# Ten pairs of feed-forward steps as seven block products, and the join of the banks ahead of two plain steps

## Chip, cores and metric

The kernel runs on one core of one Trainium2 chip. The metric is the device time of one execution in microseconds (us); lower is better. Engines are named as the profile names them: PE is TensorE's matmul, PEld its weight load, DVE is VectorE, ACT is ScalarE, POOL is GpSimd, SP is SyncE, which issues most transfers.

## The reference, cut to what matters

The reference is a stack of two transformer blocks on 256 tokens of width 1024. Eight of its stages are feed-forward layers of the same size (hidden width 2816 = 22 x 128). Four stand in the first block and four in the second, with mixers (pooling, latent attention, a hybrid of attention and convolution, gated linear attention) between them:

```python
def swiglu(u, wg, wu, wd):
    return (jax.nn.silu(u @ wg) * (u @ wu)) @ wd

h = h + 0.5 * swiglu(rmsnorm(h, g), wg, wu, wd)     # first block, 4 times
f = swiglu_2(rms_norm(h, g[0]), w_in, w_out)        # second block, 4 times
h = h + 0.5 * rms_norm(f, g[1])
```

All is in float32. The kernel keeps that accuracy by splitting each operand into a rounded high part and the rest, a low part, and by making three matmuls of each product: high x high, high x low, low x high.

## The kernel before

**Stages.** `STAGES` lists 14 stages: ffn0, pool, ffn1, kv, ffn2, mla, ffn3, final, ffn4, hyb, ffn5, ffn6, gla, ffn7. Each engine runs a program of its own, written out by hand in its own block (`@block.sync`, `@block.scalar`, `@block.vector`, `@block.tensor`, and one for GpSimd), and the engines meet on semaphores. So the order of the work on each engine is the order of the lines, and nothing is moved by a scheduler. A stage's function has the same name on every engine (`ffn`, `pooling`, ...).

**A feed-forward step.** A step is one of the 22 tiles of 128 hidden channels. `gate_up(f, p)` on PE makes gate and up of step f, 48 matmuls of 128x256, from one 1 MB tile of weights, `A`, that SP loads into `rawA`, ACT rounds into `hiA` (`split_A`, line 697) and DVE completes with `loA` (line 1313). ACT then takes the bank out (`evict`, line 852), DVE multiplies the gate by the root (`rooted`, 1458; where `late` is set), ACT applies silu (862), and DVE makes the product (`product`, 1469).

**The down part.** The product of a step (256 tokens x 128 channels, two blocks of tokens) goes times a 128x1024 weight tile `B` (two halves of 512 columns) into the four banks of `Y`, one for each block of tokens and half of the columns. Two ways stand in the kernel:

- A pair of steps as **seven block products** (`PAIRS` of them): the two steps and the two halves make a 2x2 by 2x2 product, written with seven instead of eight block products. DVE makes the sums of weights (`outer_sums` 1492, `third_sum` 1499, `fourth_sum` 1505) and of products (1512, 1515, 1518) that it needs, ACT and DVE split them (ACT 810, 816, 822, 824; DVE 1478, 1524, 1530, 1533). PE runs `first_sums` (three products) behind one `gate_up` and `last_sums` (four products) behind the next. The seven sums are gathered over all pairs in seven banks: `X` 0 to 2 and `Y` 0 to 3. The loop over pairs (`Fori(2, PAIRS)` on PE) is the same for each.
- A **plain step**: 4 halves (`down_half`, one for each block of tokens and half of the columns), each of three matmuls of 128x512; in the last of the four the third matmul is cut into two of 256. `left(m)` runs the four halves of plain step m. With `PAIRS = 9` there are `ROWS_LEFT = 4` plain steps. Their weights and products are split by `left_weights` (ACT 834), `left_weights_low` (DVE 1541), `left_product` (ACT 840) and `left_product_low` (DVE 1548). `left_tile` places the weights of plain steps 0 and 3 in `raw_halves`, and those of 1 and 2 in `sum_hi`/`sum_lo`, which the seven products use until their last matmul.

**The join.** Once the last pair's products are done (`all_sums_psum`), the seven banks are brought together in the four of `Y`: ACT copies two banks (`joint_copy`, 844), DVE adds bank 0 (1613, which needs `first_sums` alone), then makes six operations of 128x512 in a chain (1618, 1620, 1621, 1625, 1627, 1628). The one on line 1625 completes bank 1, 1627 bank 2 and 1628 bank 3. `left(0)` on PE waits in front of each of its halves for the bank it adds to:

```python
                        for half in range(2):
                            if m == 0:
                                pe.wait_ge(bank_joined, 4 * s["ffn"] + 2 * t + half + 1)
                            ins = down_half(m, t, half)
```

**The end of a stage.** The last halves raise `y_part`, once for each bank. On it wait, in the first block, `plain` (DVE 1379), which adds the result to `h`; in the second block the squares of `norm_out` (ACT 720), GpSimd's power (POOL 584, 570), and `update`'s `weighted` (DVE 1396) and `add` (DVE 1403). Between the last halves PE may start the next stage's transposes (`following`). `keep_busy` runs transposes (line 2075) whose result nobody reads, where PE would wait.

**SP's queue.** `pair_loads(j)` asks for two `A` tiles and, after the sums of weights of the pair before, for two `B` tiles. `load_A(n)` waits until DVE has split tile n-2, `load_B(n)` until DVE has completed tile n-2 of `B`, and all wait in one queue.

**One more place.** In ffn0, GpSimd multiplies the raw `A` tile of the pooling stage (tile 22) by a row of gains (`weigh_pooling`, POOL 564), as soon as it has landed.

Of the kernel before, what the change touches and what calls it, by code (L numbers as in the profile page):

```python
# [20 lines left out]
NF = F // P  # L21
# [3 lines left out]
CONV_W, CONV_TILES = 31, 4  # L25
PE_TAPS = (0, 3, 3, 3)
POOL_REACH = P + 16
PAIRS = 9
ROWS_LEFT = NF - 2 * PAIRS
GLA_HEADS, GLA_DV = 4, 256  # L30
LEVELS = 7
# [74 lines left out]
def build(nc, wa, wb, x, cols_in, rows_in, ident_in, trig_in, pool_in, penal_in, sb_in, gla_in, gate_in, taps_in,  # L106
# [8 lines left out]
    with ctx:  # L115
# [175 lines left out]
        b_hi, b_lo, b_free = sem("b_hi"), sem("b_lo"), sem("b_free")  # L291
# [171 lines left out]
        @block.sync  # L463
        def _(sp):
            asked = set()

            def load_A(n, p, first=False):

                if n in asked or n >= NA:
                    return  # L470
                asked.add(n)
                if not first:
                    sp.wait_ge(a_lo, n - 1)
                sp.dma_start(rawA[p][:, :], wa[n]).then_inc(a_loaded[p], 16)

            def load_B(n, p, first=False):
                if not first:
                    sp.wait_ge(b_lo, n - 1)
                sp.dma_start(rawB[p], wb[n]).then_inc(b_loaded[p], 16)

            sp.dma_start(ident[:, :], ident_in).then_inc(ident_loaded, 16)
            sp.dma_start(cols[:, 0:KD], cols_in[:, 0:KD]).then_inc(gain_loaded, 16)
            for t in range(TT):
                sp.dma_start(h[:, t, :], x[t]).then_inc(x_loaded[t], 16)

            sp.dma_start(rawA[0][:, 0:512], wa[0][:, 0:512]).then_inc(head_loaded[0], 16)
            sp.dma_start(rawA[0][:, 512:D], wa[0][:, 512:D]).then_inc(head_loaded[1], 16)
            sp.dma_start(rawA[0][:, D:2 * D], wa[0][:, D:2 * D]).then_inc(a_loaded[0], 16)
            for s in plan:
                a, b = s["a"], s["b"]  # L490
                if s["kind"] == "ffn":
                    pairs = PAIRS * s["ffn"]
                    if a:
                        load_A(a, a % 2)
                    load_A(a + 1, (a + 1) % 2, first=not a)
                    load_B(b, b % 2, first=not a)
                    if not a:
                        sp.dma_start(cols[:, KD:NCOL], cols_in[:, KD:NCOL]).then_inc(const_loaded, 16)
                    load_B(b + 1, (b + 1) % 2, first=not a)
                    load_A(a + 2, a % 2)  # L500

                    def pair_loads(j):
                        load_A(a + 1 + 2 * j, (a + 1) % 2)
                        load_A(a + 2 + 2 * j, a % 2)
                        sp.wait_ge(w_sum_done, pairs + j)
                        sp.wait_ge(b_lo, b + 2 * j)
                        for p in range(2):
                            sp.dma_start(rawB[(b + p) % 2], wb[b + p + 2 * j]).then_inc(b_loaded[(b + p) % 2], 16)

                    for j in range(1, PAIRS + 1):  # L510
                        pair_loads(j)
                    load_A(a + NF - 1, (a + NF - 1) % 2)
                    load_B(b + NF - 2, b % 2)
                    load_A(a + NF, a % 2)
                    load_A(a + NF + 1, (a + 1) % 2)
                    load_B(b + NF - 1, (b + 1) % 2)
                elif s["kind"] == "mla":
                    load_A(a, a % 2)
                    for g in range(4):
                        load_A(a + 1 + g, (a + 1 + g) % 2)  # L520
                        load_B(b + g, (b + g) % 2)
                    for n in range(a + 5, a + 13):
                        load_A(n, n % 2)
                elif s["kind"] == "gla":
                    for n in range(a, a + 16):
                        load_A(n, n % 2)
                        if n == a:
                            load_B(b, b % 2)
                else:
                    for n in range(a, a + A_TILES[s["kind"]]):  # L530
                        load_A(n, n % 2)
            sp.wait_ge(h_done, 4 * (total["update"] - 1) + 2)
            sp.dma_start(out[0], h[:, 0, :]).then_inc(out_done, 16)
            for half in range(2):
                sp.wait_ge(h_done, 4 * (total["update"] - 1) + 3 + half)
                sp.dma_start(out[1][:, HALF[half]], h[:, 1, HALF[half]]).then_inc(out_done, 16)
            sp.wait_ge(out_done, 48)
# [140 lines left out]
        def _(act):  # L678
# [90 lines left out]
            def ffn(s):  # L769
# [147 lines left out]
                joint_copy(X[:, 0, :], 0)  # L917
                evict(f + 1, 1)
                silu(f + 1, 1)
                split_A(a + f + 3, (a + 1) % 2)  # L920
                act.wait_ge(all_sums_psum, pairs + PAIRS)
                joint_copy(Y[:, 3, :], 1536)
                left_product(1)
                left_weights(1)
                left_weights(2)
                evict(f + 2, 0)
                split_A(a + f + 4, a % 2)
                silu(f + 2, 0)
                left_product(2)
                left_weights(3)  # L930
                evict(f + 3, 1)
                silu(f + 3, 1)
                left_product(3)
                split_A(a + f + 5, (a + 1) % 2)
                if a == 0:
                    act.wait_ge(const_loaded, 16)
                if s["second"]:
# [349 lines left out]
        def _(dve):  # L1287
# [130 lines left out]
            def ffn(s):  # L1418
# [194 lines left out]
                nc.vector.tensor_tensor(Y[:, 0, :], Y[:, 0, :], sums[:, 0:512], ALU.add).then_inc(bank_joined, 1)  # L1613
                rooted(f + 1, 1)
                product(f + 1, 1)
                split_A(a + f + 3, (a + 1) % 2)
                dve.wait_ge(all_sums_psum, pairs + PAIRS)
                nc.vector.tensor_tensor(sums[:, 512:1024], X[:, 1, :], sums[:, 0:512], ALU.add).then_inc(joint_chain, 1)
                dve.wait_ge(joint_chain, 3 * s["ffn"] + 1)
# [8 lines left out]
                nc.vector.tensor_tensor(Y[:, 3, :], Y[:, 3, :], sums[:, 1024:1536], ALU.subtract).then_inc(bank_joined, 1)  # L1628
                left_product_low(1)
                left_weights_low(1)  # L1630
                rooted(f + 2, 0)
                product(f + 2, 0)
                left_weights_low(2)
                left_product_low(2)
                split_A(a + f + 4, a % 2)
                left_weights_low(3)
                rooted(f + 3, 1)
                product(f + 3, 1)
                left_product_low(3)
                update(s, 0.5)  # L1640

            def pooling(s):
# [398 lines left out]
        def _(pe):  # L2041
# [184 lines left out]
            def ffn(s):  # L2226
# [160 lines left out]
                first_sums(PAIRS - 1, last=True)  # L2387
                gate_up(f + 1, 1)
                last_sums(PAIRS - 1, last=True)
                gate_up(f + 2, 0)  # L2390
                left(0)
                gate_up(f + 3, 1)
                left(1)
                pe.wait_ge(b_lo, b + NF - 1)
                pe.wait_ge(prod_lo, ROWS_LEFT * s["ffn"] + 3)
                for half in range(2):
                    down_half(2, 0, half)
                down_half(2, 1, 0)
                pe.wait_ge(b_lo, b + NF)
                pe.wait_ge(prod_lo, ROWS_LEFT * s["ffn"] + 4)  # L2400
                for half in range(2):
                    down_half(3, 0, half, last=True).then_inc(y_part, 1)
                down_half(3, 1, 0, last=True).then_inc(y_part, 1)
                down_half(2, 1, 1).then_inc(b_free, 1)
                following(s)
                down_half(3, 1, 1, last=True).then_inc(y_part, 1)
                owed.append(b_free)

            def pooling(s):
# [706 lines left out]
```

## Time and profile before

| what | value |
|---|---|
| time, median of 3 runs | 1855.37 us (1854.82 to 1855.79) |
| the profiled execution's own time | 1855.3 us |
| its span, first to last instruction | 1853.4 us |
| PE busy | 1823.8 us, 98% of the span |
| PE's weight loads busy | 1702.7 us, 92% |
| DVE busy | 1568.9 us, 85% |
| ACT busy | 1148.2 us, 62% |
| POOL busy | 77.7 us, 4% |
| matmuls | 13244 |
| chain that ended last | PE 88%, DVE 7%, ACT 3% |

The span is the time between the first and the last instruction; the 1.9 us by which the execution's own time is longer lie around it. Busy times of PE are those of modelled ends, with matmuls that overlap, so the pace of PE is read from the starts of its instructions. The chain that ended last is followed back from the last instruction, each time to what released it.

### The profile page before, as it was taken

The numbers are of one execution on the slowest core, as the hardware profiler recorded it, in microseconds if no ns is written. First come the engines' busy times: TensorE is split into PE (matmuls) and PEld (weight loads), VectorE is DVE, ScalarE is ACT, GpSimd is POOL, SyncE is SP. The second block draws the span as 40 slices with busy tenths as digits, with TensorE's granted clock in tenths as the row PEclk, the third lists the DMA queues.
The fourth block names the chain that finished last, engine by engine and source line by source line (L and its number), as shares of the span: only waits on it lengthen the run. The fifth ranks groups of instructions, "written<-read, shape, count | busy, mean of one in ns | idle before, by whom it ended". The sixth has DMA issues, their size and how long they took to land.

```text
span 1853.4 us, 33830 instructions
## 1 busy us (share of the span) xinstructions
PE 1823.8 (98%) x13244; PEld 1702.7 (92%) x13244; DVE 1568.9 (85%) x1996; ACT 1148.2 (62%) x1478; POOL 77.7 (4%) x101
## 2 busy tenths in 40 slices
PE   8999999999999999999999999999999999999998
PEld 8999999999998889999999998899999998889997
DVE  7998899889886749997999799899889985879996
ACT  6665666666666637665666657666666656456664
POOL 1000100000000000000100000100010002010000
PEclk9999999999999999999999999999999999999999
DMA  7655465555553146555655443565545563345553
GB/s 273 216 196 200 164 217 196 190 182 204 204 196 144 48 149 215 205 204 182 216 204 198 145 146 117 194 242 203 202 169 207 199 214 122 119 149 183 207 195 107
DMA packets 61592, 339.18 MB, mean 183 GB/s; under 512 B 6976, under 2 KB 7360, under 8 KB 33088
## 3 DMA queue, kind: packets, MB, share of 16 engines
q1 hardware_dynamic: 59472, 330.00, 51.0%
q0 software_dynamic: 2032, 7.96, 1.2%
q8 instruction: 60, 0.98, 0.2%
q14 instruction: 28, 0.23, 0.0%
HBM read 336.89 MB, written 1.05 MB: 182 GB/s over the span
## 4 chain that ended last, share of the span: by engine, by line
PE 88%; DVE 7%; ACT 3%; issue 2%; DMA 1%; POOL 1%; DVEq 0%; SPq 0%; POOLq 0%; ACTq 0%
PE X L2051 60%; PE Y L2051 26%; DVE loA L1313 2%; DVE arena L1669 1%; DMA rawA<-in_wa 1%; ACT hiA L697 1%; DVE ol L1478 1%; PE X L2092 1%; ACT arena L1011 0%; DVE xs L1396 0%; DVE h L1403 0%; DVE arena L1834 0%; DVE arena L1771 0%; DVE xl L1353 0%; PE X L2075 0%
## 5 line engine op out<-in xcount | busy, mean ns | idle before, releaser
L2051 PE MATMUL X<-xh,hiA 128*128 128x256 f32 x2464 | 680.3, 278 | 6.0 <-DVE loA L1313 3.9
L2051 PE MATMUL X<-xl,hiA 128*128 128x256 f32 x2464 | 678.0, 277 | 0.0
L2051 PE MATMUL X<-xh,loA 128*128 128x256 f32 x2464 | 669.4, 277 | 0.0
L1313 DVE TENSOR_TENSOR loA<-rawA,hiA 128x2048 fp32r<-128x2048 f32 (+1 forms) x213 | 485.2, 2278 | 59.3 <-ACT hiA L697 59.0
L2051 PEld LDWEIGHTS X<-xh,hiA 128*128 128x128 f32 x2464 | 462.8, 188 | 8.9 <-DVE loA L1313 5.3
L2051 PEld LDWEIGHTS X<-xl,hiA 128*128 128x128 f32 x2464 | 463.4, 188 | 0.0
L2051 PEld LDWEIGHTS X<-xh,loA 128*128 128x128 f32 x2464 | 457.3, 188 | 0.0
L697 ACT ACTIVATE hiA<-rawA 128x2048 fp32r<-128x2048 f32 (+1 forms) x232 | 421.9, 1820 | 50.4 <-PE Y L2051 29.8
L852 ACT ACTIVATE act_sh<-X 128x512 f32<-128x512 f32 x168 | 100.7, 599 | 388.0 <-PE X L2051 388.0
L1524 DVE TENSOR_TENSOR sum_lo<-arena,sum_hi 128x2048 fp32r<-128x2048 f32 x72 | 164.5, 2285 | 1.5 <-ACT sum_hi L816 1.5
L816 ACT ACTIVATE sum_hi<-arena 128x2048 fp32r<-128x2048 f32 x72 | 137.2, 1905 | 0.0
L862 ACT ACTIVATE act_sh<-act_sh 128x256 f32<-128x256 f32 x175 | 72.3, 413 | 69.8 <-DVE act_sh L1458 66.4
L1478 DVE TENSOR_TENSOR ol<-rawB,oh 128x1536 fp32r<-128x1536 f32 x63 | 110.3, 1751 | 0.1
L1458 DVE TENSOR_TENSOR act_sh<-act_sh,arena 128x256 f32<-128x256 f32 x147 | 62.0, 422 | 55.4 <-ACT act_sh L852 55.2
L1469 DVE TENSOR_TENSOR arena<-act_sh 128x256 f32<-128x256 f32 x169 | 71.4, 422 | 36.2 <-ACT act_sh L862 33.2
L2051 PE MATMUL X<-oh,hiA 128*128 128x256 f32 x352 | 97.8, 278 | 0.6 <-DVE loA L1313 0.6
L2051 PE MATMUL X<-ol,hiA 128*128 128x256 f32 x352 | 97.3, 276 | 0.0
L2051 PE MATMUL X<-oh,loA 128*128 128x256 f32 x352 | 97.3, 276 | 0.0
L810 ACT ACTIVATE oh<-rawB 128x1536 fp32r<-128x1536 f32 x63 | 93.2, 1479 | 1.2 <-DMA rawB<-in_wb 1.2
L1492 DVE TENSOR_TENSOR arena<-rawB 128x1024 f32<-128x1024 f32 x72 | 87.8, 1220 | 4.1 <-DMA rawB<-in_wb 2.5
L2051 PE MATMUL Y<-hiA,xh 128*128 128x512 f32 (+1 forms) x208 | 79.8, 386 | 2.6 <-DVE xl L1857 0.8
L2051 PE MATMUL Y<-sum_lo,prod_hh 128*128 128x512 f32 x208 | 81.5, 392 | 0.0
(325 smaller groups left out, 3468.8 us busy)
## 6 DMA issues: line engine op xcount, KB each, us to landing
rawA<-in_wa SPq DMA_DIRECT2D x221, 1024.0 KB, 4.9
rawB<-in_wb SPq DMA_DIRECT2D x181, 512.0 KB, 4.1
row_gain<-in_rows POOLq DMA_DIRECT2D x8, 512.0 KB, 5.0
arena<-in_gla POOLq DMA_DIRECT2D x1, 1280.0 KB, 7.7
h<-in_x SPq DMA_DIRECT2D x2, 512.0 KB, 4.2
arena<-in_taps POOLq DMA_DIRECT2D x1, 576.0 KB, 4.9
arena<-in_pool POOLq DMA_DIRECT2D x1, 544.0 KB, 5.0
rawA<-in_wa SPq DMA_DIRECT2D x2, 256.0 KB, 6.4
```

What stands on the lines that cost most here:

```text
L697: ins = nc.scalar.activation(hiA[p][:, cut], rawA[p][:, cut], ACT.Copy)
L810: nc.scalar.activation(raw_halves(s)[0], rawB_pair[:, skip:skip + 1536], ACT.Copy).then_inc(b_hi, 2)
L816: nc.scalar.activation(sum_hi[:, :], sums, ACT.Copy).then_inc(w_sum_hi, 1)
L852: nc.scalar.activation(act_sh[:, :, p, :], bank.rearrange("p (a b) -> p a b", b=TOKENS), ACT.Copy).then_inc(evicted, 1)
L862: nc.scalar.activation(act_s[:, p, :], act_s[:, p, :], ACT.Silu).then_inc(silu_done, 1)
L1313: nc.vector.tensor_tensor(loA[p][:, cut], rawA[p][:, cut], hiA[p][:, cut].bitcast(f32), ALU.subtract).then_inc(a_lo, 1)
L1458: nc.vector.tensor_tensor(act_s[:, p, :], act_s[:, p, :], root, ALU.mult).then_inc(gate_scaled, 1)
L1469: nc.vector.tensor_tensor(place, act_s[:, p, :].rearrange("p (a b) -> p a b", b=P), up_half.rearrange("p (a b) -> p a b", b=P), ALU.mult). ...
L1478: nc.vector.tensor_tensor(low, rawB_pair[:, skip:skip + 1536], high.bitcast(f32), ALU.subtract).then_inc(b_lo, 2)
L1492: nc.vector.tensor_tensor(sums[:, 0:1024].rearrange("p (a b) -> p a b", b=512), ends, twice, ALU.add).then_inc(w_sum_part, 1)
L1524: nc.vector.tensor_tensor(sum_lo[:, :], sums, sum_hi[:, :].bitcast(f32), ALU.subtract).then_inc(w_sum_lo, 1)
L2051: return say(nc.tensor.matmul(*args, **kw))
```

## The change

`PAIRS` goes from 9 to 10, so `ROWS_LEFT` goes from 4 to 2, in each of the eight feed-forward stages. Steps 18 and 19 become a tenth pair of the loop. Steps 20 and 21 are left as plain steps. Before, the `gate_up` of two further steps (20 and 21) stood behind the last `last_sums`, with the first plain step between them. Now no `gate_up` is left there: the last `last_sums` is followed by `left(0)` and then by the halves of plain step 1. On ACT and DVE the lines for the two plain steps fall away, and ACT splits the next stage's `A` tile behind the weights of plain step 1. SP issues the last two `B` tiles in the tenth `pair_loads`, and no more one by one.

```diff
-PAIRS = 9
+PAIRS = 10
 ROWS_LEFT = NF - 2 * PAIRS
@@ SP, ffn
                     for j in range(1, PAIRS + 1):
                         pair_loads(j)
-                    load_A(a + NF - 1, (a + NF - 1) % 2)
-                    load_B(b + NF - 2, b % 2)
-                    load_A(a + NF, a % 2)
                     load_A(a + NF + 1, (a + 1) % 2)
-                    load_B(b + NF - 1, (b + 1) % 2)
@@ ACT, ffn
                 silu(f + 1, 1)
-                split_A(a + f + 3, (a + 1) % 2)
                 act.wait_ge(all_sums_psum, pairs + PAIRS)
                 joint_copy(Y[:, 3, :], 1536)
                 left_product(1)
                 left_weights(1)
-                left_weights(2)
-                evict(f + 2, 0)
-                split_A(a + f + 4, a % 2)
-                silu(f + 2, 0)
-                left_product(2)
-                left_weights(3)
-                evict(f + 3, 1)
-                silu(f + 3, 1)
-                left_product(3)
-                split_A(a + f + 5, (a + 1) % 2)
+                split_A(a + f + 3, (a + 1) % 2)
@@ DVE, ffn
                 product(f + 1, 1)
-                split_A(a + f + 3, (a + 1) % 2)
                 dve.wait_ge(all_sums_psum, pairs + PAIRS)
...
                 left_product_low(1)
                 left_weights_low(1)
-                rooted(f + 2, 0)
-                product(f + 2, 0)
-                left_weights_low(2)
-                left_product_low(2)
-                split_A(a + f + 4, a % 2)
-                left_weights_low(3)
-                rooted(f + 3, 1)
-                product(f + 3, 1)
-                left_product_low(3)
                 update(s, 0.5)
@@ PE, ffn
                 last_sums(PAIRS - 1, last=True)
-                gate_up(f + 2, 0)
                 left(0)
-                gate_up(f + 3, 1)
-                left(1)
-                pe.wait_ge(b_lo, b + NF - 1)
-                pe.wait_ge(prod_lo, ROWS_LEFT * s["ffn"] + 3)
+                pe.wait_ge(b_lo, b + NF)
+                pe.wait_ge(prod_lo, ROWS_LEFT * s["ffn"] + 2)
                 for half in range(2):
-                    down_half(2, 0, half)
-                down_half(2, 1, 0)
-                pe.wait_ge(b_lo, b + NF)
-                pe.wait_ge(prod_lo, ROWS_LEFT * s["ffn"] + 4)
-                for half in range(2):
-                    down_half(3, 0, half, last=True).then_inc(y_part, 1)
-                down_half(3, 1, 0, last=True).then_inc(y_part, 1)
-                down_half(2, 1, 1).then_inc(b_free, 1)
+                    down_half(1, 0, half, last=True).then_inc(y_part, 1)
+                down_half(1, 1, 0, last=True).then_inc(y_part, 1)
                 following(s)
-                down_half(3, 1, 1, last=True).then_inc(y_part, 1)
+                down_half(1, 1, 1, last=True).then_inc(y_part, 1)
```

How the instructions stand, in the program's own order (line numbers of the changed kernel are lower, since lines fell away). On PE, ffn0, behind the last block product of the last pair (`X<-sum_hi,prod_hl` is the third matmul of the last `last_sums`; 2051, now 2027, is the line of every matmul; `X<-xh,hiA` belongs to a `gate_up`, `Y<-oh,...` to the halves of plain step 0). Before:

```order
L2051 MATMUL X<-sum_hi,prod_hh 128x512
L2051 MATMUL X<-sum_lo,prod_hh 128x512
L2051 MATMUL X<-sum_hi,prod_hl 128x256 x2
L2051 MATMUL X<-xh,hiA 128x256
L2051 MATMUL X<-xl,hiA 128x256
```

Now:

```order
L2027 MATMUL X<-sum_hi,prod_hh 128x512
L2027 MATMUL X<-sum_lo,prod_hh 128x512
L2027 MATMUL X<-sum_hi,prod_hl 128x256 x2
L2027 MATMUL Y<-oh,prod_hh 128x512
L2027 MATMUL Y<-ol,prod_hh 128x512
L2027 MATMUL Y<-oh,prod_hl 128x512
```

The 48 matmuls of a `gate_up` no longer stand between the last block product and the first half of plain step 0.

On DVE, ffn0, from the addition to bank 0 (1613, now 1599) to the update. Before:

```order
L1613 TENSOR_TENSOR Y<-Y,arena 128x512
L1458 TENSOR_TENSOR act_sh<-act_sh,arena 128x256
L1469 TENSOR_TENSOR arena<-act_sh 128x256
L1313 TENSOR_TENSOR loA<-rawA,hiA 128x2048
L1618 TENSOR_TENSOR arena<-X,arena 128x512
L1620 TENSOR_TENSOR Y<-Y,arena 128x512
L1621 TENSOR_TENSOR arena<-arena,X 128x512
```

Now:

```order
L1599 TENSOR_TENSOR Y<-Y,arena 128x512
L1444 TENSOR_TENSOR act_sh<-act_sh,arena 128x256
L1455 TENSOR_TENSOR arena<-act_sh 128x256
L1603 TENSOR_TENSOR arena<-X,arena 128x512
L1605 TENSOR_TENSOR Y<-Y,arena 128x512
L1606 TENSOR_TENSOR arena<-arena,X 128x512
L1610 TENSOR_TENSOR Y<-Y,arena 128x512
L1612 TENSOR_TENSOR Y<-Y,arena 128x512
L1613 TENSOR_TENSOR Y<-Y,arena 128x512
L1534 TENSOR_TENSOR prod_hl<-arena,prod_hh 128x256
L1527 TENSOR_TENSOR sum_lo<-rawB,sum_hi 128x1024
L1365 SCALAR_TENSOR_TENSOR h<-Y,half_line,h 128x512 x4
```

The split of an `A` tile (`loA<-rawA,hiA`) in front of the chain of the join is gone, and behind the chain come the splits of plain step 1's product and weights (1534, 1527) and then at once the update.

## Rows read from the trace of the kernel before

**Rows 1.** The page, engines: busy us, share of the span, instructions.
```profile
PE 1823.8 (98%) x13244; PEld 1702.7 (92%) x13244; DVE 1568.9 (85%) x1996; ACT 1148.2 (62%) x1478; POOL 77.7 (4%) x101
```

**Rows 2.** Waits of PE: who waited for whom, us in total, times, longest.
```profile
PE X L2051 <- DVE loA L1313: 4.5, 9, 1.2
```

**Rows 3.** Timeline of PE, ffn1: start us, duration us, engine, line, operation, tiles.
```profile
354.24 0.28 PE L2051 MATMUL X<-xh,loA 128*128 128x256 f32 x1
354.35 0.39 PE L2051 MATMUL Y<-sum_hi,prod_hh 128*128 128x512 f32 x1
...
356.86 0.40 PE L2051 MATMUL X<-sum_hi,prod_hl 128*128 128x256 f32 x2
357.09 0.29 PE L2051 MATMUL X<-xh,hiA 128*128 128x256 f32 x1
...
362.55 0.39 PE L2051 MATMUL Y<-oh,prod_hh 128*128 128x512 f32 x1
...
365.29 0.29 PE L2051 MATMUL X<-xh,hiA 128*128 128x256 f32 x1
```

**Rows 4.** Timeline of PE, ffn1: the last first_sums of the loop.
```profile
331.11 0.39 PE L2051 MATMUL X<-oh,prod_hh 128*128 128x512 f32 x1
...
333.17 0.29 PE L2051 MATMUL X<-xh,hiA 128*128 128x256 f32 x1
```

**Rows 5.** Timeline of DVE, ffn1, around the join; in brackets idle before, and releaser.
```profile
356.09 0.43 DVE L1469 TENSOR_TENSOR arena<-act_sh 128x256 f32<-128x256 f32 x1 [0.48 <-ACT act_sh L862]
...
360.11 0.68 DVE L1618 TENSOR_TENSOR arena<-X,arena 128x512 f32<-128x512 f32 x1
...
362.03 0.69 DVE L1625 TENSOR_TENSOR Y<-Y,arena 128x512 f32<-128x512 f32 x1
...
363.23 0.69 DVE L1628 TENSOR_TENSOR Y<-Y,arena 128x512 f32<-128x512 f32 x1
363.82 0.41 DVE L1548 TENSOR_TENSOR prod_hl<-arena,prod_hh 128x256 fp32r<-128x256 f32 x1
364.16 1.22 DVE L1541 TENSOR_TENSOR sum_lo<-rawB,sum_hi 128x1024 fp32r<-128x1024 f32 x1
```

**Rows 6.** Timeline of ACT, ffn1, around the join.
```profile
354.55 0.60 ACT L852 ACTIVATE act_sh<-X 128x512 f32<-128x512 f32 x1 [3.07 <-PE X L2051]
...
358.55 2.00 ACT L834 ACTIVATE sum_hi<-rawB 128x1024 fp32r<-128x1024 f32 x2
```

**Rows 7.** Timeline of ffn0, a wait of PE that ends on DVE.
```profile
22.50 2.29 DVE L1313 TENSOR_TENSOR loA<-rawA,hiA 128x2048 fp32r<-128x2048 f32 x1 [0.39 <-ACT hiA L697]
...
24.84 0.38 PE L2051 MATMUL X<-xh,hiA 128*128 128x256 f32 x1 [1.20 <-DVE loA L1313]
```

**Rows 8.** Timeline of DVE, end of ffn5.
```profile
1353.15 0.75 DVE L1403 SCALAR_TENSOR_TENSOR h<-xs,rstd,h 128x512 f32<-128x512 f32 x1 [0.62 <-POOL rstd L570]
1353.82 1.28 DVE L1396 SCALAR_TENSOR_TENSOR xs<-Y,row_gain 128x512 f32<-128x512 f32 x2
```

**Rows 9.** Timeline of POOL, then of DVE, end of ffn3.
```profile
876.93 0.57 POOL L570 TENSOR_TENSOR rstd<-ms_eps,minus_half 128x1 f32<-128x1 f32 x1
...
877.67 1.41 DVE L1661 SCALAR_TENSOR_TENSOR h<-h,rstd,row_gain 128x512 f32<-128x512 f32 x2
```

**Rows 10.** Timeline of ffn0, DVE and POOL; then the page, transfers: median us to landing.
```profile
159.45 2.29 DVE L1313 TENSOR_TENSOR loA<-rawA,hiA 128x2048 fp32r<-128x2048 f32 x1
...
169.40 4.63 POOL L564 TENSOR_TENSOR rawA<-rawA,row_gain 128x2048 f32<-128x2048 f32 x1 [140.29 <-DMA rawA<-in_wa]
...
173.16 1.15 DVE L1548 TENSOR_TENSOR prod_hl<-arena,prod_hh 128x256 fp32r<-128x256 f32 x1
...
rawA<-in_wa SPq DMA_DIRECT2D x221, 1024.0 KB, 4.9
```

**Rows 11.** Stretches: busy us of each engine, PE clock granted, DMA share, GB/s.
```profile
1846.00:1849.00 3.00, 0.97 (x7) 0.68 (x5) 2.40 (x5) 1.00 (x4) 1.87 (x4) 1.00 0.00 0
1849.00:1853.40 4.40, 0.00 (x0) 0.00 (x0) 1.92 (x3) 0.00 (x0) 0.39 (x1) 0.71 0.62 238
```

## The prediction

> **What bounds the kernel now.** I read the page's table of engines first [rows 1]: PE is busy over 98% of the span, DVE over 85%. The list of PE's waits comes next [rows 2]: its largest entry, over the whole execution, is 4.5 us in nine waits, none over 1.2 us. So PE is the bound, and what PE no longer has to do is saved, unless a wait takes its place. The timeline of PE at the end of a feed-forward stage gives the pace, from start to start [rows 3]. A `gate_up` takes 362.55 - 357.09 = 5.46 us, the four block products of `last_sums` 357.09 - 354.35 = 2.74 us, a plain step (four halves) 365.29 - 362.55 = 2.74 us, so 0.685 us a half. The three products of `first_sums` take 333.17 - 331.11 = 2.06 us [rows 4]. Last comes the timeline of DVE around the join [rows 5]: its six operations run in a chain, one about every 0.6 us, and behind them come the splits of plain step 1. The reader is to see that PE does not notice this now, since it has a `gate_up` of 5.46 us to make meanwhile.
>
> **What PE saves.** Two plain steps cost 2 x 2.74 = 5.48 us, the same two as seven products 2.06 + 2.74 = 4.80 us. The `gate_up` of both stay. That is 0.68 us a stage, and 8 x 0.68 = 5.4 us in all. The loop's pace of 2 x 5.46 + 4.80 = 15.72 us a pair is PE's own, so a tenth round adds no wait. DVE does more for a pair of products than for two plain steps, but it kept up nine times a stage, and one more round of the same loop has the same cover.
>
> **What the join now costs.** Let zero be the moment at which PE could start on the first half of plain step 0, right behind the last block product (357.09 in ffn1).
> - The chain starts when the last matmul is done. That matmul starts 0.12 us before zero (the second of the two that begin at 356.86) [rows 3]. From a matmul's start to the engine that waits for its end it takes 0.31 us: 354.24 to ACT's 354.55 [rows 3, 6]. So the chain starts at 0.19. DVE is free by then: the last product ends at 356.09 + 0.43 = 356.52, that is -0.57 [rows 5]. The split of an `A` tile that stood in front of the chain is gone.
> - Bank 1 is complete 362.03 + 0.69 - 360.11 = 2.61 us after the chain's start [rows 5], at 2.80, and PE starts 0.05 us later: DVE's 22.50 + 2.29 = 24.79 against PE's 24.84 [rows 7]. PE has the half on bank 0 to do until 0.685, then stands still until 2.85, for 2.17 us. The first matmul behind a wait takes 0.38 where others take 0.28 us [rows 3, 7]: 0.10 us more.
> - Banks 2 and 3 come one operation later each (0.6 us), faster than a half takes (0.685), so they cost nothing. Plain step 0 ends at 2.85 + 0.10 + 3 x 0.685 = 5.01.
> - Plain step 1 needs its weights. Their low part ends 364.16 + 1.22 - 360.11 = 5.27 us after the chain's start [rows 5], so PE starts at 0.19 + 5.27 + 0.05 = 5.51. ACT's part is no limit: it splits two such tiles in 2.00 us [rows 6], and it starts when DVE does. PE stands still for another 0.50 us, pays 0.10 again, and ends at 5.61 + 4 x 0.685 = 8.35.
> - Without waits it would end at 5.48. The cost is 2.87 us a stage, 23.0 us in all. Bounds: without the two delays behind waits it is 0.3 us less, and with operations of the chain at 0.05 us more each (semaphores) it is 0.3 more, so 20.6 to 25.4 us.
>
> **What goes with the filler.** Before, one half of another plain step stood between the third and the fourth `y_part`. Now the four come 0.685 us apart, so the first three are raised 0.685 us later against the end of PE's work. Where a stage of the second block ends, DVE's `add` waits for the power of token block 0, which depends on the second `y_part`, and the rest is a chain on DVE [rows 8]. There the shift lies wholly on the path: 4 x 0.685 = 2.7 us (ffn4 to ffn7). At the end of ffn3 the power is ready at 876.93 + 0.57 = 877.50 and used at 877.67 [rows 9], so 0.17 is cover and 0.5 us is left. I take the same for ffn1, whose next stage also scales by that power, and nothing for ffn0 and ffn2, where the fourth `y_part` is the later one. Sum 3.7 us. Bounds: 0, if other work covers it, and 8 x 0.685 = 5.5.
>
> **GpSimd in ffn0.** SP asks for tile 22 once DVE has split tile 20, which ends at 159.45 + 2.29 = 161.74. The transfer takes 4.9 us [rows 10], so it has landed at about 166.7. GpSimd's multiplication of 4.63 us then falls into DVE's busiest stretch, the tenth round, and not on the join. A short split on DVE (two inputs in SBUF) that met it took 1.15 us [rows 10] where others take 0.41 [rows 5], and ended as the multiplication did (169.40 + 4.63 = 174.03 against 173.16 + 1.15 = 174.31), while the additions with an input in PSUM ran on at 0.69. So the operations of DVE with both inputs in SBUF wait it out. The cost lies between 0 (DVE's lead covers it) and 4.63 us (no lead), once. I take the middle, 2.3. The Trainium skill, page "SBUF — State Buffer", section "SBUF: two separate sides", calls the port pair of VectorE and GpSimd an exclusive lock, held for a whole instruction. By that rule, with no lead at all, the sum would be 2.3 us more, 1881.2 us; the trace agrees with the lock as far as that one row goes.
>
> **What costs nothing.** The `B` tile for the next stage's second step now waits for the last low split, at 5.46, which is 2.9 us before the end. Its transfer lies beside the next stage's transposes and first `gate_up`; only if it outlasted them would DVE's first sums of weights, and then `first_sums`, come late. SP's other waits keep their order. The splits that fell away on ACT and DVE stood beside PE's work.
>
> **Sum.** -5.4 + 23.0 + 3.7 + 2.3 = 23.6 us. The profiled execution took 1855.3 us, 0.1 from the median of the runs shown, so the forecast is 1855.3 + 23.6 = **1878.9 us**. About 0.2% (3.7 us) is what a measurement of this kernel can tell from no change.
>
> **Rivals.**
> - *The join hides, and only the saving is left.* PE has 0.685 us of work on bank 0 and a stage saves 0.68 us. If bank 1 came within some 1.4 us of the last product, and the weights of plain step 1 within some 4 us, it would be no slower. With no wait at all: 1855.3 - 5.4 = 1849.9 us. For it speaks only that PE shows no such wait now. Against it, four operations of the chain cannot start before the last product is there, and they take 2.61 us [rows 5]. Chance 0.02.
> - *Only the join shows.* The shift of `y_part` is covered by the next stage and GpSimd's work falls into DVE's slack: 1855.3 - 5.4 + 23.0 = 1872.9 us. For it: the boundaries have transposes and loads of their own. Against it: rows 8 show no cover. Chance 0.20.
> - *DVE comes late to the join.* It is free only 0.76 us before the chain can start (356.52 against 357.28) [rows 5]. If the tenth round leaves it 1.5 us late, each stage loses 0.75 us more, 6 us in all: 1884.9 us. Against it, the round before ended in the same way. Chance 0.12.
> - *The clock falls in the new wait.* Behind PE's last matmul the granted clock was still 1.00 over the stretch to 1849.0, and its mean over the next 4.4 us, with no matmul, was 0.71 [rows 11]: it fell to the lower level (1.2 of 2.4 GHz) after a longer idle time than the 2.17 us here. If it fell in each tail all the same, the seven halves behind it (4.8 us) would take twice as long: 8 x 4.8 = 38 us on top, 1917 us. It decides where PE's clock reads well under 1.00 in the tails. The Trainium skill, page "TensorE: Matmul & The Clock Gate", Part 1, says that an idle TensorE goes back to half rate; it speaks against this change, and the rows here, at full clock through shorter idle times, do not bear it out for 2.17 us. Chance 0.03.
>
> **How the numbers follow.** The forecast's own case has 0.62, the four rivals 0.02, 0.20, 0.12 and 0.03, and 0.01 is left for no change that can be measured. The bounds of the terms add to 1855.3 - 5.4 + 20.6 = 1870.5 at the least and 1855.3 - 5.4 + 25.4 + 5.5 + 4.6 = 1885.4 at the most. All of them at one end is unlikely, so the range starts at 1872.0, below the case with only the join, and ends at 1885.5, which takes in a late DVE. Faster has 0.02, same 0.01, slower 0.97.
>
> **What would show it.** In the changed kernel, PE should wait eight times for the operation that completes bank 1, about 2.2 us each, and eight times for the low part of plain step 1's weights, about 0.5 us. The time from the last block product to the end of the last half should be 8.35 us. DVE's chain should start about 0.2 us behind the last product, with the same 2.61 us to bank 1. Round the loop, PE's pair should still take 15.72 us, with no new waits except in the last round of ffn0, where GpSimd's 4.63 us should begin near 167 us. The add at the end of ffn5 should come 0.7 us later against the end of PE's matmuls. The forecast is wrong if the wait for bank 1 is under 1 us, if PE waits inside the loop of all stages, or if the clock in the tails is not 1.00.

## The result, and the profile after

The changed kernel takes 1885.13 us (median of 4 runs, 1884.65 to 1887.39), the kernel before 1855.38 on the same chip. The ratio is 1.0163, 95% interval 1.0151 to 1.0175, so about 30 us slower. The forecast was 23.6 us slower, 1878.9 us, and the range ended at 1885.5. By the ratio it is 1855.37 x 1.0163 = 1885.6 (1883.4 to 1887.8 over the interval): just beyond the range, and 6 us of it were not foreseen.

The page of the changed kernel, span and table of engines, answers to [rows 1].

```profile
span 1882.8 us, 34104 instructions
PE 1829.8 (97%) x13220; PEld 1704.6 (91%) x13220; DVE 1615.1 (86%) x2044; ACT 1158.3 (62%) x1478; POOL 79.5 (4%) x101
```

The list of PE's waits answers to [rows 2].

```profile
PE Y L2027 <- DVE Y L1610: 16.5, 8, 2.3
PE X L2027 <- DVE loA L1299: 4.7, 9, 1.2
PE Y L2577 <- DVE arena L1747: 3.7, 4, 1.5
PE X L2072 <- DVE xs L1332: 3.7, 2, 2.0
...
PE Y L2027 <- DVE sum_lo L1527: 1.2, 4, 0.3
```

The first line is new: eight waits for `Y L1610`, the operation that completes bank 1, 2.06 us each. The fourth, before the `hyb` stage, is larger than any wait of PE in the kernel before, where it was 1.0 us at the longest. The last is new too, but there are four of these waits, not eight. The reader should stop at that four: it is the trace of something that the forecast left out.

First a tail in which all went as forecast: PE at the end of ffn5. It answers to [rows 3].

```profile
1365.58 0.40 PE L2027 MATMUL X<-sum_hi,prod_hl 128*128 128x256 f32 x2
1365.81 0.40 PE L2027 MATMUL Y<-oh,prod_hh 128*128 128x512 f32 x1
...
1368.68 0.50 PE L2027 MATMUL Y<-oh,prod_hh 128*128 128x512 f32 x1 [2.02 <-DVE Y L1610]
1369.02 0.40 PE L2027 MATMUL Y<-ol,prod_hh 128*128 128x512 f32 x1
...
1371.34 0.50 PE L2027 MATMUL Y<-sum_hi,prod_hh 128*128 128x512 f32 x1 [0.32 <-DVE sum_lo L1527]
1371.67 0.40 PE L2027 MATMUL Y<-sum_lo,prod_hh 128*128 128x512 f32 x1
...
1373.99 0.40 PE L2027 MATMUL Y<-sum_hi,prod_hl 128*128 128x256 f32 x2
```

DVE there answers to [rows 5, 8].

```profile
1366.01 0.69 DVE L1603 TENSOR_TENSOR arena<-X,arena 128x512 f32<-128x512 f32 x1 [0.78 <-PE X L2027]
...
1367.94 0.69 DVE L1610 TENSOR_TENSOR Y<-Y,arena 128x512 f32<-128x512 f32 x1
...
1370.07 1.22 DVE L1527 TENSOR_TENSOR sum_lo<-rawB,sum_hi 128x1024 fp32r<-128x1024 f32 x1
...
1375.06 0.75 DVE L1389 SCALAR_TENSOR_TENSOR h<-xs,rstd,h 128x512 f32<-128x512 f32 x1 [0.61 <-POOL rstd L566]
```

Zero is 1365.81. The chain starts at 0.20, bank 1 is complete at 1367.94 + 0.69 = 1368.63 (2.82), PE goes on at 2.87, with 0.34 to the next matmul where 0.23 is usual. The weights end 5.28 us after the chain's start, and PE's second wait ends at 5.53. DVE waited 0.78 us for PE, so it was not late.

Now the tail of ffn0. PE's timeline, then DVE's:

```profile
184.03 0.39 PE L2027 MATMUL Y<-oh,prod_hl 128*128 128x512 f32 x1
186.75 0.50 PE L2027 MATMUL Y<-oh,prod_hh 128*128 128x512 f32 x1 [2.33 <-DVE Y L1610]
187.09 0.45 PE L2027 MATMUL Y<-ol,prod_hh 128*128 128x512 f32 x1
187.34 0.63 PE L2027 MATMUL Y<-oh,prod_hl 128*128 128x512 f32 x1
187.77 0.63 PE L2027 MATMUL Y<-oh,prod_hh 128*128 128x512 f32 x1
...
190.33 0.57 PE L2027 MATMUL Y<-sum_hi,prod_hh 128*128 128x512 f32 x1
190.74 0.39 PE L2027 MATMUL Y<-sum_lo,prod_hh 128*128 128x512 f32 x1
190.96 0.39 PE L2027 MATMUL Y<-sum_hi,prod_hl 128*128 128x512 f32 x1
```
```profile
188.14 1.22 DVE L1527 TENSOR_TENSOR sum_lo<-rawB,sum_hi 128x1024 fp32r<-128x1024 f32 x1
```

And the stretches of both tails (columns as in [rows 11]: the granted clock follows the busy times of the five engines):

```profile
184.00:186.70 2.70, 0.42 (x2) 0.00 (x0) 2.67 (x6) 2.70 (x4) 0.00 (x0) 1.00 0.83 340
187.30:190.60 3.30, 3.30 (x10) 2.66 (x9) 2.06 (x3) 0.11 (x1) 0.00 (x0) 0.50 0.21 20
190.80:194.00 3.20, 3.20 (x20) 2.81 (x19) 2.61 (x4) 1.76 (x5) 0.30 (x1) 1.00 0.35 140
...
1365.70:1368.60 2.90, 0.97 (x6) 0.49 (x4) 2.56 (x5) 2.59 (x4) 0.00 (x0) 1.00 0.00 0
```

In ffn0 the clock was full while PE stood still, and it was down within 0.6 us of PE's going on (186.75; the stretch at 0.50 starts at 187.30). Eight slots, from 187.34 to 190.74, are 0.43 us apart instead of 0.23: 3.40 against 1.84 us, 1.56 lost. Part comes back: the weights were ready at 188.14 + 1.22 = 189.36, before PE came for them at 190.33, so the second wait (0.32) and its slow restart (0.11) are gone. That leaves 1.1 us. So there are four waits for `sum_lo` and not eight, since in the other four tails the clock had fallen.

The next table is worked out from the starts of PE's rows, in us. "Loop" is from the end of the first `last_sums` to that of the last, "tail" from there to the end of the last half, "boundary" from there to the end of the next stage's first `last_sums`, or to the end of the span behind ffn7 (its column: after less before).

| stage | loop after | tail after | loop + tail, less before | clock fell | boundary behind it |
|---|---|---|---|---|---|
| ffn0 | 143.00 | 9.67 | +5.02 | in the tail | +0.65 |
| ffn1 | 141.48 | 9.36 | +3.18 | in the tail | +0.25 |
| ffn2 | 141.48 | 9.28 | +2.23 | | +0.54 |
| ffn3 | 141.48 | 8.39 | +2.21 | | +0.64 |
| ffn4 | 141.48 | 8.39 | +2.21 | in the boundary | +2.16 |
| ffn5 | 141.48 | 8.41 | +2.24 | | +0.87 |
| ffn6 | 141.48 | 9.39 | +3.21 | in the tail | +0.21 |
| ffn7 | 141.48 | 9.37 | +3.20 | in the tail | +0.69 |

(ffn2's tail is 0.86 us longer than the others' in the kernel before too.) With -0.11 ahead of ffn0 this adds to +29.4 us, the difference of the two spans. A stage whose clock stays up costs +2.21, where the forecast had 2.87 - 0.68 = 2.19. What is left of the tails is 1.0 us each for ffn1, ffn6, ffn7, and 2.8 for ffn0.

In ffn0 GpSimd's multiplication and DVE, then PE, stand so:

```profile
166.77 4.62 POOL L560 TENSOR_TENSOR rawA<-rawA,row_gain 128x2048 f32<-128x2048 f32 x1 [137.76 <-DMA rawA<-in_wa]
166.81 5.13 DVE L1491 TENSOR_TENSOR arena<-arena,rawB 128x512 f32<-128x512 f32 x1
172.55 0.47 PE L2027 MATMUL X<-oh,prod_hh 128*128 128x512 f32 x1 [0.60 <-DVE prod_hl L1516]
```

It begins at 166.77 (forecast: near 167). A sum of weights with both inputs in SBUF took 5.13 us, and PE then waited for a product's low part. The loop of ffn0 is 1.5 us longer than the others (143.00 against 141.48).

### The profile page after: what moved, and what is told of

It reads as the page before. It is cut to its first block, busy times and chain, and to the rows that moved or that the text cites. A ratio compares the mean times of both kernels' runs of the same rounds, so it can differ in the third digit from the quotient of the medians.

```text
span 1882.8 us, 34104 instructions
## 1 busy us (share of the span) xinstructions
PE 1829.8 (97%) x13220; PEld 1704.6 (91%) x13220; DVE 1615.1 (86%) x2044; ACT 1158.3 (62%) x1478; POOL 79.5 (4%) x101
## 4 chain that ended last, share of the span: by engine, by line
PE 84%; DVE 10%; ACT 3%; issue 2%; POOL 1%; DMA 0%; DVEq 0%; SPq 0%; ACTq 0%; POOLq 0%
PE X L2027 59%; PE Y L2027 23%; DVE loA L1299 2%; DVE arena L1810 1%; DVE arena L1645 1%; PE X L2068 1%; DVE ol L1464 1%; ACT hiA L693 0%; ACT arena L997 0%; POOL ms_eps L580 0%; DVE h L1389 0%; DVE xs L1382 0%; DVE arena L1747 0%; DMA h<-in_x 0%; DVE xl L1339 0%
## 5 line engine op out<-in xcount | busy, mean ns | idle before, releaser
L1510 DVE TENSOR_TENSOR sum_lo<-arena,sum_hi 128x2048 fp32r<-128x2048 f32 x80 | 182.8, 2285 | 1.5 <-ACT sum_hi L812 1.5
L812 ACT ACTIVATE sum_hi<-arena 128x2048 fp32r<-128x2048 f32 x80 | 152.5, 1906 | 3.9 <-DVE arena L1491 3.9
L1464 DVE TENSOR_TENSOR ol<-rawB,oh 128x1536 fp32r<-128x1536 f32 x70 | 122.6, 1752 | 0.1
L806 ACT ACTIVATE oh<-rawB 128x1536 fp32r<-128x1536 f32 x70 | 103.6, 1479 | 1.1 <-DMA rawB<-in_wb 1.1
L1478 DVE TENSOR_TENSOR arena<-rawB 128x1024 f32<-128x1024 f32 x80 | 97.6, 1220 | 4.4 <-DMA rawB<-in_wb 2.4
L2027 PE MATMUL Y<-oh,prod_hh 128*128 128x512 f32 x168 | 68.1, 405 | 14.4 <-DVE Y L1610 14.4
```

What stands on the lines that cost most here:

```text
L806: nc.scalar.activation(raw_halves(s)[0], rawB_pair[:, skip:skip + 1536], ACT.Copy).then_inc(b_hi, 2)
L812: nc.scalar.activation(sum_hi[:, :], sums, ACT.Copy).then_inc(w_sum_hi, 1)
L1464: nc.vector.tensor_tensor(low, rawB_pair[:, skip:skip + 1536], high.bitcast(f32), ALU.subtract).then_inc(b_lo, 2)
L1478: nc.vector.tensor_tensor(sums[:, 0:1024].rearrange("p (a b) -> p a b", b=512), ends, twice, ALU.add).then_inc(w_sum_part, 1)
L1510: nc.vector.tensor_tensor(sum_lo[:, :], sums, sum_hi[:, :].bitcast(f32), ALU.subtract).then_inc(w_sum_lo, 1)
L2027: return say(nc.tensor.matmul(*args, **kw))
```

## Experiments

Theory A is the forecast's mechanism plus the clock: each tail pays 2.2 us in any case, and a fall of the clock, where PE stands still for some 2 us, about 1 us more. In every ratio below, 1 is the kernel before. The rivals are in each expectation.

**Does the clock cost 5 us, and can it be kept up?** `e1_fill16` puts 16 transposes whose result nobody uses into the wait; `e7_fill6` six.

```diff
                         for half in range(2):
+                            if m == 0 and (t, half) == (0, 1):
+                                pe.wait_ge(evicted, (NF - 1) * (s["ffn"] + 1))
+                                keep_busy(16)
```

> The changed kernel, with 16 transposes that nobody reads on PE between the half on bank 0 and the wait for bank 1 (about 1.9 us of the 2.2 us of standing still). Theory A (the missing part of the time is the clock: five stretches of 3.4 us at the lower level, each up to 1.7 us where PE has work): the stretches in the tails are gone, no tail is over 8.45 us except ffn0's, and the time falls from 1885.1 by 4 to 5.5 us, to 1879.6 to 1881. Theory B (the clock's falls lie where PE waits anyway, and the missing part is DVE and the stage ends): the time stays within 1 us of 1885.1.

Measured: 1880.02 us, ratio 1.0136 [1.0120, 1.0151], 5.1 us under the changed kernel. Every tail took 8.39 to 8.43 us (ffn0 8.73, ffn2 9.31). The list of PE's waits in this kernel, and its timeline in ffn0:

```profile
PE Y L2027 <- DVE sum_lo L1527: 2.5, 8, 0.3
PE Y L2027 <- DVE Y L1610: 2.5, 8, 0.6
```
```profile
185.52 1.91 PE L2051 MATMUL X<-ident 128*128 128x128 f32 x16
188.02 0.50 PE L2027 MATMUL Y<-oh,prod_hh 128*128 128x512 f32 x1 [0.59 <-DVE Y L1610]
188.35 0.39 PE L2027 MATMUL Y<-ol,prod_hh 128*128 128x512 f32 x1
```

The waits for `sum_lo` are eight again. The transposes shorten nothing in the chain; the tails got shorter by the clock alone. Theory A held, with one thing left over: the profiled run of this kernel had another fall, in its first step, behind a wait of 1.81 us for a low part of weights, and it lost 1.3 us there against the changed kernel:

```profile
12.65:16.00 3.35, 2.92 (x14) 2.76 (x13) 3.27 (x8) 3.22 (x6) 0.00 (x0) 0.50 0.88 354
```

> The changed kernel with 6 transposes that nobody reads (about 0.7 us) instead of 16 in front of the wait for bank 1, so PE stands still for about 1.5 us. Theory A (the clock falls when PE has stood still for long enough in the stretch before): most falls in the tails are gone already, 1880 to 1882 us. Theory B (any wait at this place lets it fall, however short): as many falls as with no transposes, about 1885 us.

Measured: 1880.24 us, ratio 1.0135 [1.0118, 1.0152], no fall in any tail. From the timeline of PE in ffn5's tail:

```profile
1364.96 0.82 PE L2051 MATMUL X<-ident 128*128 128x128 f32 x6
1367.14 0.50 PE L2027 MATMUL Y<-oh,prod_hh 128*128 128x512 f32 x1 [1.36 <-DVE Y L1610]
```

So six do as well as sixteen: after standing still 1.4 to 1.7 us the clock stayed up in eight of eight tails. Both kernels keep a fall before the `hyb` stage. `e9_fill_both` therefore adds to e1 ten transposes there (`keep_busy(34)` to `keep_busy(44)`).

> The changed kernel with 16 transposes that nobody reads ahead of the wait for bank 1, and 44 instead of 34 at the start of the hybrid stage. Theory A (the one fall of the clock that is left, behind the wait of 2.3 us at the end of ffn4, costs about 1.5 us): 1878 to 1879 us, with no stretch at the lower level but at the start and the end. Theory B (it costs nothing there): 1880 us, as with the 16 alone.

Measured: 1879.99 us, ratio 1.0135 [1.0120, 1.0151]: the median didn't move. In the trace the step shows. The boundary behind ffn4 is +0.83 instead of +2.31 us, and up to PE's last matmul no stretch is at the lower level. The reason for the median is probably in e1's runs: its profiled one, with two falls, had a span of 1880.7 us at a mean clock of 0.997, the other three 1877.7 to 1878.5 at 0.998 to 0.999. The profiled run of e9, with no fall, had 1878.4 at 0.999. So most of e1's runs probably lacked these falls; runs without a trace can't prove it.

**What does GpSimd cost in ffn0?** `e2_small_pool` multiplies 2 of each 256 columns, so most of the pooling stage's gains are left out.

```diff
-                nc.gpsimd.tensor_tensor(raw, raw, gain, ALU.mult).then_inc(pool_weighted, 1)
+                nc.gpsimd.tensor_tensor(raw[:, :, :, 0:2], raw[:, :, :, 0:2], gain[:, :, :, 0:2], ALU.mult).then_inc(pool_weighted, 1)
```

> The changed kernel with GpSimd's multiplication cut to 2 of each 256 columns (it leaves out most of the gains of the pooling stage). Theory A (the multiplication holds up DVE in the tenth round of ffn0): PE's two waits of about 0.6 us in that round go, the join starts at 0.2 instead of 0.5 us, and the time falls by 1.5 to 2 us against the changed kernel. Theory B (the waits in ffn0 have another cause, such as the late tile): no change within 0.5 us. The clock's falls may move in either case, by up to 1.7 us each.

Measured: 1881.41 us, ratio 1.0149 [1.0133, 1.0165]. ffn0's loop is 141.48 us, as in the other stages. POOL and DVE in ffn0:

```profile
165.99 0.36 POOL L560 TENSOR_TENSOR rawA<-rawA,row_gain 128x16 f32<-128x16 f32 x1 [137.61 <-DMA rawA<-in_wa]
166.19 0.71 DVE L1491 TENSOR_TENSOR arena<-arena,rawB 128x512 f32<-128x512 f32 x1
```

The same sum of weights takes 0.71 instead of 5.13 us. Loop and tail of ffn0 cost +2.21 here and +4.06 in e1, whose clock stayed up as well, so GpSimd costs 1.8 us, once; the rest of the 4.4 us that DVE lost was its lead over PE. In this kernel the clock fell in the tails of ffn3, ffn4 and ffn7 (9.46, 9.40, 9.39 us) and not in those of ffn0, ffn1 and ffn6: which tails it meets is not set by the stage.

**What went with the filler?** `e3_before_no_filler` is the kernel before with nothing but that half moved.

```diff
                 down_half(2, 1, 0)
+                down_half(2, 1, 1).then_inc(b_free, 1)
...
                 down_half(3, 1, 0, last=True).then_inc(y_part, 1)
-                down_half(2, 1, 1).then_inc(b_free, 1)
```

> The kernel before, with the last half of plain step 2 moved ahead of the halves of plain step 3, so that the four y_part come 0.685 us apart; nothing else. Theory A (the ends of stages wait for the second y_part): 0.65 us at the ends of ffn4 to ffn7 and ffn1, 0.5 at ffn3, together 3.5 to 4.5 us slower than before. Theory B (the ends of stages are covered): within 1 us of before.

Measured: 1860.68 us, ratio 1.0031 [1.0019, 1.0043], 6.1 us slower. The tails are unchanged (21.91 us). The boundaries behind ffn0 to ffn7 are +0.41, +0.24, +0.47, +0.62, +2.05, +0.89, +0.09, +0.70. PE ahead of the `hyb` stage, and the clock of the stretch behind:

```profile
1066.22 0.49 PE L2096 MATMUL X<-xs,h 128*128 128x128 f32 x2 [2.02 <-DVE xs L1346]
```
```profile
1067.60:1070.90 3.30, 3.30 (x18) 3.30 (x17) 1.62 (x6) 1.83 (x5) 0.00 (x0) 0.50 0.43 159
```

So the later `y_part` costs 5.5 us behind the eight stages, of which some 1.3 is the clock. The expectation had left that out; without it the 4.2 lie within it. (The profiled run also lost 0.4 us ahead of ffn0, where nothing was changed.)

**Is the bare join the cost, apart from the tenth pair?** `e4_before_join_bare` keeps nine pairs and takes the cover from the join.

```diff
                 last_sums(PAIRS - 1, last=True)
-                gate_up(f + 2, 0)
                 left(0)
+                gate_up(f + 2, 0)
```

and on ACT and DVE the split of the third `A` tile goes behind the join.

> The kernel before with nine pairs, with left(0) ahead of both gate_up, and the split of the A tile behind the join on ACT and DVE: only the cover of the join is taken away. Theory A (the join in the open costs 2.27 us a stage by itself): 18 us slower than before, plus up to 1.7 us for each tail in which the clock falls, so 1873 to 1885. Theory B (the cost of the change is in the tenth pair and not in the join): under 5 us slower.

Measured: 1892.32 us, ratio 1.0203 [1.0189, 1.0217], slower than every theory said. The list of PE's waits:

```profile
PE Y L2051 <- DVE Y L1624: 16.1, 8, 2.0
PE X L2051 <- ACT act_sh L852: 6.2, 8, 0.8
```

The wait for bank 1 is the one of the changed kernel, eight times 2.0 us. The edit brought a second: the next `gate_up` now waits 0.78 us for the eviction of the one before. The tails are +3.5 to +3.7 us in five stages and +5.1 to +5.3 in three, where the clock fell. Of the 3.5, counted from the next possible start, 2.3 is the wait for bank 1 with its slower restart and 1.0 the new wait with its own; the `gate_up` behind it takes 0.2 us more than usual, which I have not traced. A fall costs about 1.6 us here and not 1.0, probably because no wait for the weights stands behind it to cover a part. The mechanism held, the size was a miss. The profiled run, 1888.31 us, is also the fastest of the five; the others had mean clocks of 0.993 to 0.995 against its 0.997.

**Can a tenth pair pay if the join has cover?** `e5_cover` puts only the last pair's first five products behind `gate_up(20)`, joins under `gate_up(21)`, and adds the other two products to the joined banks.

```diff
                 gate_up(f, 0)
-                first_sums(PAIRS - 1, last=True)
-                gate_up(f + 1, 1)
+                lone_sum(PAIRS - 1)
                 last_sums(PAIRS - 1, last=True)
-                left(0)
+                gate_up(f + 1, 1)
+                late_sums(PAIRS - 1)
```

> Ten pairs, with a cover for the join. Of the last pair only the products that fill X 0 to 2 and Y 2 and 3 are made behind gate_up of step 20. The join follows under gate_up of step 21 (5.46 us), and the last two products, being sums into Y 0 and 1, are added to the joined banks behind it, with the two plain steps; the half for bank 3 of plain step 0 stands between the third and the fourth y_part, as before the change. Theory A (the tenth pair itself saves 0.68 us a stage, and all the loss is in the bare join, the clock behind it and the missing half): no wait for the join on PE, no fall of the clock in the tails, 5.4 us saved less 1.8 us for GpSimd in ffn0, so 3 to 5 us faster than before (ratio about 0.998). Theory B (ten pairs ask too much of DVE): PE waits in the tails, and the time is above the kernel before.

> The same with the half for bank 3 of plain step 0 ahead of the halves of plain step 1, so that the four y_part come 0.685 us apart. Theory A: 4 to 6 us slower than the kernel with it in between, as moving it cost 6 us in the kernel before, and so about as fast as before the change. Theory B (the half's place mattered only for the phase of the clock): within 1 us of the kernel with it in between.

Measured: e5 1871.96 us, ratio 1.0093 [1.0076, 1.0110]; e6 (the same with the half in front of the first `y_part`) 1872.34, ratio 1.0094 [1.0077, 1.0111]. A miss: slower than before, not faster. DVE, then PE, in ffn1 of e5:

```profile
372.56 0.42 DVE L1452 TENSOR_TENSOR arena<-act_sh 128x256 f32<-128x256 f32 x1 [0.48 <-ACT act_sh L855]
372.90 2.28 DVE L1296 TENSOR_TENSOR loA<-rawA,hiA 128x2048 fp32r<-128x2048 f32 x1
375.11 0.69 DVE L1594 TENSOR_TENSOR Y<-Y,arena 128x512 f32<-128x512 f32 x1
...
381.12 0.47 PE L2024 MATMUL Y<-sum_hi,prod_hh 128*128 128x512 f32 x1 [1.53 <-DVE prod_hl L1531]
```

The split of an `A` tile (2.28 us) stands in front of the join, and PE waits 1.53 us for a product behind it. ffn7, which has no such split, costs +0.18 us, ffn1 and ffn3 to ffn6 +1.8 to +1.9. The half's place makes no difference to the whole here, as PE waits for the product in either order: in e6 the loops and tails together are 4.2 us shorter than in e5, and the boundaries 5.4 us longer. `e8_cover_late_split` moves that split on DVE behind the last low split.

> The kernel with ten pairs and the join under a gate_up, with DVE's split of the last A tile (2.28 us, needed only by the next stage) moved from in front of the join to behind the split of the last product. Theory A (in the kernel without this move PE lost 2.4 us a stage, since this split puts the join off): the waits of 1.6 and 0.6 us in each tail shrink to under 0.3 us together, minus up to 1.3 us for the update of h in the first block's stages, so 1853 to 1860 us. Theory B (DVE has more work for ten pairs than the tail holds, wherever it stands): no more than 3 us are won against 1872.

Measured: 1865.60 us, ratio 1.0060 [1.0046, 1.0074]. That is 6.4 us better than e5 and still 11 us slower than before, so the expectation missed again. In ffn5 DVE, then PE:

```profile
1358.27 0.42 DVE L1452 TENSOR_TENSOR arena<-act_sh 128x256 f32<-128x256 f32 x1
1359.17 0.42 DVE L1531 TENSOR_TENSOR prod_hl<-arena,prod_hh 128x256 fp32r<-128x256 f32 x1 [0.48 <-ACT prod_hh L833]
1359.74 0.47 PE L2024 MATMUL Y<-sum_hi,prod_hh 128*128 128x512 f32 x1 [0.43 <-DVE prod_hl L1531]
```

ffn1 and ffn3 to ffn7 now cost +0.13 to +0.17 us: the pair's saving of 0.68 is gone in the wait shown (0.59 from the next possible start, and 0.08 for the slower restart) and in 0.16 of the same kind at the first half of plain step 0. ffn0 costs +5.6: its tenth round meets GpSimd here too, where a sum of weights took 5.11 us, PE then waited 2.77 us for the low part of the sums, and the clock fell. The boundaries behind ffn0 to ffn3 add 3.6, one of them with a fall of the clock in it. So half of the 10.4 us between the two spans (1863.8 and 1853.4 us) lies in ffn0; e8 with the small multiplication of e2 was not run. I found no version with ten pairs that beats the kernel before.

## Why the prediction was right or wrong

It was right on the sign, and on the largest terms to a tenth of a microsecond a stage. On the time it was 6 us short, and nearly all of that is the step that priced the clock at nothing. One of its own signs of being wrong came: the clock in four of the tails was not 1.00.

- **What PE saves, what the join costs.** Forecast 23.0 - 5.4 = 17.6 us, or 2.19 a stage; measured 8 x 2.21 = 17.7. The tail was to be 8.35 us and is 8.39 where the clock stays up; the waits were to be 2.17 and 0.50, and are 2.02 to 2.33 and 0.32 by the list's reckoning (it counts from the end of the last matmul, I from the next possible start: there the wait of 2.02 is 2.17). The chain's start and its lengths to bank 1 and to the weights hold within 0.02.
- **The clock: the step that failed.** The rival said that rows 11 do not bear out a fall for 2.17 us, gave it 0.03, and the sum had nothing for it. It fell in four tails of eight and once at a boundary, 4 x 1.0 + 1.4 = 5.4 us. Rows 11 say what happened after PE's very last matmul, once; nowhere in the kernel before did PE stand still for 2 us in front of more work: the longest wait in its whole list is 1.5 us (the last number of the row below), and 1.2 us in the group shown [rows 2]. So the trace of before could not speak against a fall behind a wait of 2.17 us. The size was wrong too: 4.8 us a tail assumed all seven halves at half rate. The clock was back within them, and part was covered by the wait for the weights: 1.0 us a tail. e1 and e7 show the cause: with transposes in the wait no tail had a fall, and 5 us came back. With hindsight, a price between 0 and the 1.0 us measured here, at its middle of 0.5 a tail, would have put the forecast 4 us higher, at about 1883.

```profile
PE Y L2610 <- DVE arena L1771: 3.7, 4, 1.5
```

- **The clock, by the page.** The Trainium skill, page "TensorE: Matmul & The Clock Gate", Part 1, which I named as speaking against the change, says that an idle TensorE returns to half rate. The trace agrees as far as the level goes, with a granted clock of 0.50 from 187.3 to 190.6; here it came with PE at work again, behind a wait of 2.33 us.
- **What goes with the filler.** Forecast 3.7 us; the boundaries measure 6.0, less 1.4 for the clock 4.6. The four stages of the second block were to give 0.685 each: behind ffn5 and ffn7 they give 0.87 and 0.69, behind ffn4 about 0.8 with the clock taken off (0.8 in e2 and e9, where it stayed up), behind ffn6 only 0.21. ffn0 and ffn2, at which I took nothing, give 0.65 and 0.54. So the sum came nearer than its parts, and that is luck in part. That `add` of DVE at the end of ffn5 comes 1.07 us after PE's last pair of matmuls starts (1375.06 - 1373.99); before it was 0.4 (1353.15 [rows 8] less the 1352.75 of the row below): 0.7 later, as forecast.

```profile
1352.75 0.40 PE L2051 MATMUL Y<-oh,prod_hl 128*128 128x256 f32 x2
```

- **GpSimd in ffn0.** Taken at the middle of 0 and 4.63, 2.3 us; it is 1.8 us. The middle had no working behind it, so its nearness is luck. The multiplication began 0.2 us from the forecast time. The Trainium skill's page "SBUF — State Buffer", section "SBUF: two separate sides", calls the ports that DVE and GpSimd share an exclusive lock; the 5.13 us of a 0.71 us operation agree, and the sum by that rule with no lead at all, 4.63, did not come, because DVE had a lead.
- **The other rivals.** The join did not hide. "Only the join shows", 1872.9, missed both smaller terms. DVE was not late in ffn1 to ffn7; in ffn0 the chain began 0.33 us later than there (184.09 against a zero of 183.56), behind GpSimd's delay.

## What to carry to other kernels

A faster inner form (0.68 us a stage) is worth nothing if reaching it takes the cover from a dependent chain on another engine (2.87 us a stage): price the chain from its first operation that cannot start early to its last that is waited for. Where a change makes the bound engine stand still longer than it ever did before, the trace of before can't exclude that its clock falls; put a price with bounds on it, and look in the trace after for a wait that is missing as well as for one that is new. Six matmuls in the wait whose result nobody uses bought back 5 of the 30 us.

## What the hardware showed that was not expected

- The length of the wait alone doesn't decide whether the clock falls. Standing still 2.0 to 2.3 us in front of the join, PE's clock fell in four of eight tails in the changed kernel, three of eight in e2, three of eight in e4. In the same kernel waits of 2.02 us ended both ways. After 1.4 to 1.7 us (e7) it fell in none of eight, after 0.3 to 0.6 (e1, e9) in none of sixteen. But these are no bounds: at the start of e1 it fell behind a wait of 1.81 us.
- In the changed kernel it fell after PE had gone on (within 0.6 us, in ffn0), so the half-rate stretch lay on work and not on the wait. One such stretch cost 1.0 us in its tails, where a later wait covers part of it, 1.3 to 1.5 at the boundary before `hyb` (changed kernel, e1, e3), and about 1.6 in e4's tails.
- Runs of one kernel differ by how many falls they meet: the changed kernel's slowest of four runs, 1887.39 us, had a mean clock of 0.993, the other three, 1884.65 to 1885.28, had 0.995.
